# A hybrid attention and convolution layer on eight cores: other pieces, another order of products and earlier folds in the opening feed

### Which function is being tuned?

```python
xn   = rms_norm(x, norm_g)                       # x: 1 x 2048 x 1024, float32
proj = xn @ w_in
q, k, v, g_attn, b_gate, c_gate, h_in, g_conv = split(proj)
q, k = partial_rope(q), partial_rope(k)          # first 16 of 64 of each head
attn = sliding_window_sink_attention(q, k, v, sinks)   # window 128, 8 query heads, 2 key/value heads
y_attn = attn * silu(g_attn)
y_conv = b_gate * causal_short_conv(c_gate * h_in, conv_w) * silu(g_conv)   # width 3
out  = rms_norm(x + concat(y_attn, y_conv) @ w_out, final_g)
```

### Which lines change?

The first six items come in five pieces instead of eleven: K|V of k 0; K|V of k 1 to 3; Q of k 0 to 3; K|V of k 4 to 7; Q of k 4 to 7. x comes in four (k 0, 1, 2 to 3, 4 to 7), all started by SyncE, where ScalarE's queue had started the first. The splits go k by k within a piece (`SPLITS`, 16 steps). TensorE waits for the high parts, does high-by-high for all token blocks, then low x by high w, then high x by low w. ScalarE squares the halves of x after steps 7 and 11, and VectorE folds them after steps 9 and 13, where it had folded them after the feed. The rope table is loaded behind the last piece, as before.

```diff
@@ -66,8 +66,10 @@
 
 FIRST = 6
 
-PIECES = [(0, 1, 0, 2), (0, 1, 2, 6), (1, 2, 0, 2), (1, 2, 2, 6), (2, 4, 0, 2), (2, 4, 2, 6), (4, 6, 0, 2),
-          (4, 6, 2, 6), (6, 8, 0, 2), (6, 7, 2, 6), (7, 8, 2, 6)]
+X_PIECES = [(0, 1), (1, 2), (2, 4), (4, 8)]
+PIECES = [(0, 1, 0, 2), (1, 4, 0, 2), (0, 4, 2, 6), (4, 8, 0, 2), (4, 8, 2, 6)]
+
+SPLITS = [(i, k, j0, j1) for i, (k0, k1, j0, j1) in enumerate(PIECES) for k in range(k0, k1)]
 assert [kind for kind, _ in ITEMS[:FIRST]] == ["K", "V"] + ["Q"] * PAIRS
 LAST = 3
 assert all(kind == "O" for kind, _ in ITEMS[N - LAST:])
@@ -88,8 +90,9 @@
 LO_AHEAD = 3
 
 
-SQUARES_AFTER = {6: 0, 8: 1}
-SQUARE_SLOT = [2, 3]
+SQUARES_AFTER = {7: 0, 11: 1}
+HALVES_SLOT = 1
+FOLDS_AFTER = {9: 0, 13: 1}
 ROPE_TABLE_SLOT = 6
 SUM_SLOT = 6
 SUM_AT = 0
@@ -122,7 +125,7 @@
 assert all(ITEMS[s][0] != "O" for s in [*TURN_SLOT, *PV_SLOT, SUM_SLOT, SPREAD_SLOT])
 for slots in (Q_OUT_SLOT, Q_ROPE_SLOT, Q_TURN_SLOT, Q_HIGH_SLOT, Q_LOW_SLOT, QK_SLOT, TURN_SLOT, PV_SLOT):
     assert list(slots) == sorted(slots)
-assert K_OUT_SLOT <= V_HIGH_SLOT and SQUARE_SLOT[0] <= SQUARE_SLOT[1] and Q_ROPE_SLOT[0] >= K_ROPE_SLOT
+assert K_OUT_SLOT <= V_HIGH_SLOT and Q_ROPE_SLOT[0] >= K_ROPE_SLOT
 assert all("C" not in (a[0], b[0]) or a[0] != b[0] for a, b in zip(ITEMS, ITEMS[1:]))
 
 TH = 4
@@ -136,7 +139,6 @@
 WARM_UP = 12
 
 STEPS_ROPE = 4
-ROPE_AFTER = 10
 HALF = ROT_DIM // 2
 ROPES = TILES * 2 * ROT_DIM
 STEPS_CONV = CONV_K
@@ -253,7 +255,7 @@
 
         w_in_sbuf = [sem(f"w_in_sbuf{i}") for i in range(RAW)]
         w_piece_in = [sem(f"w_piece_in{i}") for i in range(len(PIECES))]
-        x_piece_in = [sem(f"x_piece_in{i}") for i in range(len(PIECES))]
+        x_piece_in = [sem(f"x_piece_in{i}") for i in range(len(X_PIECES))]
         g_in_in = sem("g_in_in")
         taps_in = sem("taps_in")
         sinks_in = sem("sinks_in")
@@ -395,12 +397,12 @@
 
             for i, (k0, k1, j0, j1) in enumerate(PIECES):
                 rows = slice(k0 * P, k1 * P)
-                if j0 == 0 and i:
-                    sp.dma_start(x[:, k0:k1], x_t[:, k0:k1]).then_inc(x_piece_in[i], 16)
+                if i < len(X_PIECES):
+                    x0, x1 = X_PIECES[i]
+                    sp.dma_start(x[:, x0:x1], x_t[:, x0:x1]).then_inc(x_piece_in[i], 16)
                 sp.dma_start(w_raw[:, j0:j1, rows], w_items[j0:j1, :, rows].rearrange("j p c -> p j c"))\
                     .then_inc(w_piece_in[i], 16)
-                if i == ROPE_AFTER:
-                    sp.dma_start(rope_raw, rope[0:ROT_DIM]).then_inc(rope_in, 16)
+            sp.dma_start(rope_raw, rope[0:ROT_DIM]).then_inc(rope_in, 16)
             for j in range(FIRST, RAW):
                 load_w(j)
             sp.dma_start(taps[:, :, :], taps_t).then_inc(taps_in, 16)
@@ -515,12 +517,11 @@
                     act.wait_ge(proj_done, j - SPLIT + 1)
                 act.activation(w_split[:, j % SPLIT, 0], w_raw[:, j % RAW], ACT.Copy).then_inc(w_hi, 1)
 
-            def split_piece(i):
-                k0, k1, j0, j1 = PIECES[i]
-                rows = slice(k0 * P, k1 * P)
+            def split_piece(s):
+                i, k, j0, j1 = SPLITS[s]
+                rows = slice(k * P, (k + 1) * P)
                 if j0 == 0:
-                    act.wait_ge(x_piece_in[i], 16)
-                for k in range(k0, k1) if j0 == 0 else ():
+                    act.wait_ge(x_piece_in[next(n for n, (_, x1) in enumerate(X_PIECES) if k < x1)], 16)
                     act.activation(x_hi[:, k], x[:, k], ACT.Copy, scale=g_in[:, k:k + 1])\
                         .then_inc(x_hi_done, 1)
                 act.wait_ge(w_piece_in[i], 16)
@@ -647,12 +648,11 @@
                 act.wait_ge(made, MADE.index(ITEMS[j]) + 1)
                 act.activation(mix_hi[:, tile], y[:, tile], ACT.Copy).then_inc(mix_hi_done, 1)
 
-            act.dma_start(x[:, 0:1], x_t[:, 0:1]).then_inc(x_piece_in[0], 16)
             act.dma_start(g_in[:, :], g_in_t).then_inc(g_in_in, 16)
             act.wait_ge(zeroed, 1)
             act.activation(ones[:, :], zeros[:, :], ACT.Exp)
             act.wait_ge(g_in_in, 16)
-            for i in range(len(PIECES)):
+            for i in range(len(SPLITS)):
                 split_piece(i)
                 if i in SQUARES_AFTER:
                     square_half(SQUARES_AFTER[i])
@@ -731,16 +731,16 @@
                 dve.tensor_tensor(w_split[:, j % SPLIT, 1], w_raw[:, j % RAW],
                                   w_split[:, j % SPLIT, 0].bitcast(F32), ALU.subtract).then_inc(w_lo, 1)
 
-            def split_piece(i):
-                k0, k1, j0, j1 = PIECES[i]
-                rows = slice(k0 * P, k1 * P)
-                for k in range(k0, k1) if j0 == 0 else ():
+            def split_piece(s):
+                i, k, j0, j1 = SPLITS[s]
+                rows = slice(k * P, (k + 1) * P)
+                if j0 == 0:
                     dve.wait_ge(x_hi_done, k + 1)
                     dve.scalar_tensor_tensor(x_lo[:, k], x[:, k], g_in[:, k:k + 1],
                                              x_hi[:, k].bitcast(F32), ALU.mult, ALU.subtract)\
                         .then_inc(x_lo_done, 1)
-                dve.wait_ge(w_hi_piece, i + 1)
-                last = i == len(PIECES) - 1
+                dve.wait_ge(w_hi_piece, s + 1)
+                last = s == len(SPLITS) - 1
                 dve.tensor_tensor(w_split[:, j0:j1, 1, rows], w_raw[:, j0:j1, rows],
                                   w_split[:, j0:j1, 0, rows].bitcast(F32), ALU.subtract)\
                     .then_inc(w_lo if last else w_lo_piece, FIRST if last else 1)
@@ -933,14 +933,13 @@
 
             dve.memset(k_st[:, 0].bitcast(F32), 0.0).then_inc(zeroed, 1)
             dve.wait_ge(g_in_in, 16)
-            for i in range(len(PIECES)):
+            for i in range(len(SPLITS)):
                 split_piece(i)
+                if i in FOLDS_AFTER:
+                    add_squares(FOLDS_AFTER[i])
 
             for s in range(N):
-                for i in range(2):
-                    if s == SQUARE_SLOT[i]:
-                        add_squares(i)
-                if s == SQUARE_SLOT[1]:
+                if s == HALVES_SLOT:
                     add_halves()
                 if s == ROPE_TABLE_SLOT:
                     copy_ropes()
@@ -1047,23 +1046,26 @@
         @block.tensor
         def _(pe):
             PASSES = ((0, 0), (0, 1), (1, 0))
+            FIRST_PASSES = ((0, 0), (1, 0), (0, 1))
 
             def first_products():
 
-                for i, (k0, k1, j0, j1) in enumerate(PIECES):
-                    if i < len(PIECES) - 1:
-                        pe.wait_ge(w_lo_piece, i + 1)
-                    else:
-                        pe.wait_ge(w_lo, FIRST)
-                    for k in range(k0, k1):
-                        pe.wait_ge(x_lo_done, k + 1)
+                for s, (_, k, j0, j1) in enumerate(SPLITS):
+                    pe.wait_ge(x_hi_done, k + 1)
+                    pe.wait_ge(w_hi_piece, s + 1)
+                    for n, (v, w) in enumerate(FIRST_PASSES):
+                        if v == 1:
+                            pe.wait_ge(x_lo_done, k + 1)
+                        if w == 1 and s < len(SPLITS) - 1:
+                            pe.wait_ge(w_lo_piece, s + 1)
+                        if w == 1 and s == len(SPLITS) - 1:
+                            pe.wait_ge(w_lo, FIRST)
                         for b in range(TILES) if j0 == 0 else range(1, TILES):
                             dst = kv_out[b] if j0 == 0 else q_out[b - 1]
-                            for n, (v, w) in enumerate(PASSES):
-                                mm = pe.matmul(dst, (x_hi, x_lo)[v][:, k, b * P:(b + 1) * P],
-                                               w_split[:, j0:j1, w, k * P:(k + 1) * P],
-                                               start=k == 0 and n == 0, stop=k == KT - 1 and n == 2)
-                    if k1 == KT:
+                            mm = pe.matmul(dst, (x_hi, x_lo)[v][:, k, b * P:(b + 1) * P],
+                                           w_split[:, j0:j1, w, k * P:(k + 1) * P],
+                                           start=k == 0 and n == 0, stop=k == KT - 1 and n == 2)
+                    if k == KT - 1:
                         mm.then_inc(proj_done, j1 - j0)
 
             def product(j, inside):
```

### What did one profiled run look like?

How to read it: one execution, slowest core, us unless ns; L and a number is a source line. 1 busy time by engine, 2 the same in 40 slices (tenths; PEclk the granted TensorE clock), 3 DMA queues, 4 the chain that set the end, 5 groups by cost and what they waited for, 6 DMA issues and landing times.

```text
span 130.3 us, 2677 instructions; the slowest of 8 cores (128.4 to 130.3 us)
## 1 busy us (share of the span) xinstructions
PE 119.1 (91%) x822; PEld 111.5 (86%) x822; DVE 92.9 (71%) x168; ACT 85.7 (66%) x180; POOL 29.0 (22%) x39
## 2 busy tenths in 40 slices
PE   4849999999999999999999999999999999999900
PEld 4648989898999999899999999999989888888900
DVE  1072576797498799998988895899659989903660
ACT  3173499627698959459896897489998674202460
POOL 3000000000502004000255069905682000000530
PEclk9999999999999999999999999999999999999995
DMA  1979999559999978633456337305896000000044
GB/s 28 200 176 231 357 320 307 175 164 253 323 312 332 264 292 213 239 89 125 148 174 220 109 151 185 142 0 200 255 282 239 0 3 3 0 5 0 0 161 161
DMA packets 11055, 22.27 MB, mean 171 GB/s; under 512 B 1424, under 2 KB 6288, under 8 KB 11040
## 3 DMA queue, kind: packets, MB, share of 16 engines
q1 hardware_dynamic: 10608, 21.76, 54.3%
q10 hardware_dynamic: 432, 0.33, 0.9%
HBM read 21.04 MB, written 1.05 MB: 170 GB/s over the span
## 4 chain that ended last, share of the span: by engine, by line
PE 81%; DMA 9%; SPq 2%; issue 2%; DVE 2%; ACT 1%; POOLq 0%; DVEq 0%; ACTq 0%
PE ps_proj L1085 44%; DMA w_raw<-in_w_items 9%; PE ps_s L1190 9%; PE ps_s L1063 7%; PE ps_t L1190 4%; PE ps_s L1152 3%; PE ps_o L1182 3%; PE ps_r L1190 2%; PE ps_o L1190 2%; SPq L400 2%; PE ps_t L1167 1%; PE ps_proj L1063 1%; PE ps_o L1063 1%; PE ps_t L1063 1%; DVE w_split L744 1%
## 5 line engine op out<-in xcount | busy, mean ns | idle before, releaser
L1085 PE MATMUL ps_proj<-x_hi,w_split 128*128 128x256 f32 (+1 forms) x320 | 61.0, 285 | 0.0
L1085 PEld LDWEIGHTS ps_proj<-x_hi,w_split 128*128 128x128 f32 x320 | 50.8, 190 | 0.1
L1085 PE MATMUL ps_proj<-x_lo,w_split 128*128 128x256 f32 (+1 forms) x160 | 45.2, 282 | 0.0
L731 DVE TENSOR_TENSOR w_split<-w_raw,w_split 128x1024 fp32r<-128x1024 f32 x28 | 34.5, 1237 | 0.7 <-ACT w_split L516 0.5
L516 ACT ACTIVATE w_split<-w_raw 128x1024 fp32r<-128x1024 f32 x28 | 29.1, 1054 | 4.9 <-PE ps_proj L1063 3.7
L1085 PEld LDWEIGHTS ps_proj<-x_lo,w_split 128*128 128x128 f32 x160 | 30.4, 190 | 0.2
L456 POOL TENSOR_TENSOR x<-x,r_all 128x256 f32<-128x256 f32 x4 | 5.5, 1380 | 30.2 <-DVE x L861 30.2
L744 DVE TENSOR_TENSOR w_split<-w_raw,w_split 128x512 fp32r<-128x512 f32 (+2 forms) x11 | 7.9, 736 | 5.7 <-ACT w_split L527 5.7
L1063 PE MATMUL ps_s<-w_split,x_hi 128*128 128x512 f32 x32 | 10.9, 424 | 0.3 <-DVE w_split L744 0.3
L527 ACT ACTIVATE w_split<-w_raw 128x512 fp32r<-128x512 f32 (+2 forms) x11 | 7.1, 659 | 3.6 <-DMA w_raw<-in_w_items 3.5
L739 DVE SCALAR_TENSOR_TENSOR x_lo<-x,g_in,x_hi 128x384 fp32r<-128x384 f32 x8 | 4.7, 615 | 6.5 <-ACT x_hi L524 6.5
(11 more groups left out here) (147 smaller groups left out, 229.3 us busy)
## 6 DMA issues: line engine op xcount, KB each, us to landing
w_raw<-in_w_items SPq DMA_DIRECT2D x30, 512.0 KB, 6.7
w_raw<-in_w_items SPq DMA_DIRECT2D x7, 256.0 KB, 9.8
x<-in_x_t SPq DMA_DIRECT2D x3, 384.0 KB, 10.5
x<-in_g_final SPq DMA_DIRECT2D x1, 512.0 KB, 5.2
q_rows<-in_x_own SPq DMA_DIRECT2D x1, 512.0 KB, 5.4
probs<-in_x_own SPq DMA_DIRECT2D x1, 512.0 KB, 4.8
out<-q_rows SPq DMA_DIRECT2D x2, 256.0 KB, 2.4
w_raw<-in_w_items SPq DMA_DIRECT2D x2, 128.0 KB, 5.3
```

Source lines behind the costliest of these rows:

```text
L731: dve.tensor_tensor(w_split[:, j % SPLIT, 1], w_raw[:, j % RAW], w_split[:, j % SPLIT, 0].bitcast(F32), ALU.subtract).then_inc(w_lo, 1)
L1085: mm = pe.matmul(bank(j), w_split[:, j % SPLIT, w, k * P:(k + 1) * P], (x_hi, x_lo)[v][:, k, W - n:], start=k == 0 and i == 0, stop=k == K ...
```

### How fast was the old version?

| | before |
|---|---|
| time, median of 3 | 131.94 us (131.8 to 143.96) |
| the profiled execution: its own time, its span | 131.82 us, 130.3 us |
| spans of the 8 cores | 128.4 to 130.3 us |
| PE busy | 119.1 us (91%) |
| DVE, ACT, POOL busy | 92.9, 85.7, 29.0 us |
| shares of the chain that ended last | PE 81%, DMA 9%, SPq 2%, DVE 2% |
| HBM read, written | 21.04 MB, 1.05 MB |

### What happened to the run time?

New time over old: 1.0209, so slower.

The changed kernel takes 135.93 us (median of 4 runs, 134.53 to 145.41) against 132.05 us before (131.8 to 143.96); the ratio is 1.0209, 95% interval 1.0143 to 1.0275. The ratio leaves out the runs in a slow state (143.96 us before; 145.41 and 136.75 us after, the latter with one single core at 135.2 us) and the medians keep them, hence the two do not match. It is slower. Whether by more or less than 2% stays open.

What follows compares the result with a forecast made beforehand. The prediction took TensorE to bound the kernel almost everywhere: 131.9 us, less 1.2 us for the earlier start, plus 0.2 us of waiting at the first Q piece, gives 130.9 us, range 129.5 to 132.6 us.

Steps and rivals of the forecast that it cites:

- TensorE bounds the kernel: Almost everywhere: the feed's products run from 8.45 to 31.18 us with one further wait of 0.29 us, then PE stays busy.
- the end moves by as much as the feed wins or loses: Behind the feed nothing gets cheaper and the order stays, so the feed's gain or loss should move the end equally.
- The gain of the start: Opening: high-by-high needs only high parts, there at about 7.45 us instead of 8.45; g_in about 0.4 us earlier; 1.2 us in all.
- what the change may lose lies at the first Q piece: Feed opening: Q of k 0 now needs the whole piece of four k, behind 2.4 MB of transfers; 0.2 us loss taken.
- The first Q piece itself: Q of k 0 to 3 in the feed: in at about 13 us near 300 GB/s, PE waiting 0.2 us.
- The strongest rival in the prediction: Transfers keep the old rate, Q of k 0 ready at 16.4 us, 2 us wait, then half pace: 133.5 us; no separate chance.
- TensorE runs at half pace until 13.5 us: Opening: about half pace kept until 13.5 us, so K|V of k 0 to 3, 36 matmuls, ends near 14 to 14.5 us.

### Why was the prediction wrong?

The main cause of the measured outcome: in the opening TensorE ran out of data. The change puts K|V of k 1 to 3 into one transfer of 384 KB and ahead of every Q; TensorE, which now starts on high parts alone at 5.75 us, is through with K|V of k 0 two microseconds later and waits. On the four cores with the longest spans (131.6 to 133.0 us) it waits 3.2 to 4.5 us in the feed, where the kernel before waited at most 0.8 us on any core, and loses 2.3 to 4.1 us at half pace, where it lost 1.4 to 2.8 us before. With the eleven pieces of before put back, and all else of the change kept, the kernel took 132.08 us against 132.49 us before (ratio 0.999, 0.9954 to 1.0026), where the change stands at 1.0209 (1.0143 to 1.0275).

Point by point:

- That TensorE bounds the kernel, and that the end moves by as much as the feed wins or loses: right only in part. In the change the feed ends 1.99 us later on the core of the trace, and the span is 2.7 us longer; the other 0.7 us lies behind the feed. On core 4, whose span of 132.5 us is the second longest, what follows the feed takes 100.9 us, where it took 98.9 to 99.4 us on every core before. Its rows show a second cost of the pieces:

```profile
34.31 1.06 ACT L518 ACTIVATE w_split<-w_raw 128x1024 fp32r<-128x1024 f32 x1 [5.40 <-DMA w_raw<-in_w_items]
...
35.48 1.23 DVE L731 TENSOR_TENSOR w_split<-w_raw,w_split 128x1024 fp32r<-128x1024 f32 x1 [2.27 <-ACT w_split L518]
...
36.62 0.25 DVE L768 COPY rope_rows<-ps_proj 128x96 f32<-128x96 f32 x1
37.02 0.36 PE L1087 MATMUL ps_proj<-x_hi,w_split 128*128 128x258 f32 x1 [1.10 <-DVE rope_rows L768]
```

  PE waits for VectorE's copy of the rope table, which stands behind the split of an item whose weights came late. They go into a buffer of the feed, which is free only when the last split of the feed is through. With a last piece of 1 MB and four splits that is 5.1 to 5.7 us after its landing, against 1.9 to 2.9 us before and 2.6 to 3.7 us with the old pieces put back alone, and so SyncE started the transfer at 25.2 to 29.0 us instead of 22.8 to 25.9 us. What this costs by itself was not isolated. Nor does an earlier end of the feed pay in full: with the old pieces and the early start the feed ended up to 2.3 us earlier and the time did not fall, as what followed the feed grew from 98.9 to 99.4 us to 99.1 to 101.1 us, with new waits of up to 1.3 us at the sums of squares and 1.7 us at the rope table's copy.
- The gain of the start, put at 1.2 us: the mechanism was right and the size too small. It is 2.70 us (8.45 to 5.75 us). The small transfer that scales x released ScalarE at 4.49 instead of 6.51 us, 2.0 us earlier where 0.4 was taken.
- **The step that failed** is the sentence that what the change may lose lies at the first Q piece. The wait for K|V of k 1 to 3 was put at nothing, without a reason. In the kernel before, Q of k 0 and of k 1 stood between the pieces of K|V and kept PE busy while those came; the core of the trace there had no wait between 8.45 and 18 us. The change takes that work away and brings the need for k 1 to 7.7 us and for k 2 to 13 us at the latest. The bytes that must have landed for K|V of k 1, itself included, are 896 KB in either kernel. They were in at 7.7 to 9.4 us before, when PE came to them only at 11.8 us and later, and at 8.3 to 10.8 us in the change; at 10.35 us on the core of the trace. x of k 2 was in at about the time at which it was in before (12.64 us against 12.44 us), only PE now needed it at once.
- The first Q piece itself: the forecast had it in at 13 us and took 0.2 us of waiting for it. It landed at 12.2 to 12.5 us on the four cores with the short spans and at 14.5 to 15.4 us on the others; the same bytes were in at 12.7 to 15.7 us before, so larger runs did not speed the opening on every core. It made no wait on core 0, which by then was behind it, and 0.3 us on four of the others. The strongest rival in the prediction, a wait of 2 us with half pace after it and 133.5 us, had the right kind of loss at the wrong piece.
- That TensorE runs at half pace until 13.5 us: mis-sized. On core 0 it lasted, with its waits between, until about 18 us, and the loss is 4.1 instead of 2.7 us. On the eight cores the loss is 2.3 to 4.1 us with waits of 3.2 us and more, and 0.8 to 2.2 us with waits of 1.9 to 2.6 us; part of it lies ahead of the wait, as on core 0 the first nine products already started 0.21 us apart. The cleanest case is core 6, whose nine products of K|V of k 0 ran at full pace before a wait of 4.50 us. Its stretches:

```profile
5.00:8.00 3.00, 1.91 (x12) 1.71 (x11) 0.75 (x2) 0.53 (x2) 0.00 (x0) 1.00 0.88 159
8.00:11.00 3.00, 0.00 (x0) 0.00 (x0) 0.62 (x1) 0.27 (x2) 0.00 (x0) 0.67 0.98 284
11.00:14.00 3.00, 2.58 (x12) 2.61 (x13) 1.89 (x5) 2.01 (x5) 0.00 (x0) 0.50 1.04 334
14.00:16.00 2.00, 2.00 (x12) 2.00 (x12) 1.07 (x4) 1.45 (x3) 0.00 (x0) 0.54 1.00 356
```

  The granted clock falls from 1.00 to 0.50 (2.4 to 1.2 GHz) during the wait and is still there three microseconds after the products resumed. The Trainium skill, "TensorE: Matmul & The Clock Gate", Part 1, says that "the default state is throttled, and activity releases the throttle". The trace agrees: 4.50 us without matmuls, then 0.50.
- That one core was read for eight. The time is that of the slowest core. In the profiled execution four cores of the changed kernel are at 127.4 to 128.6 us and four at 131.6 to 133.0 us, where all eight had been at 128.4 to 130.3 us. Which cores are slow changes from run to run, but some always were: each of the four runs had a core at 132.9 us or more. The average of the cores moved by 0.6 us, the maximum by 2.7 us.

What is shown and what is argued. Shown: the pieces and their order cost the time; splits, passes, folds and the early start together neither won nor cost, and were not tried apart. Shown too, by one execution of each kernel: transfers behind the piece explain only some 0.7 us of its lateness, as with all of them held back K|V of k 1 still began at 9.32 us on average instead of 10.05 us, and the kernel took 139.07 us. With K|V of k 1 as a transfer of its own, of 128 KB, its products began at 7.80 us on average, but the kernel still took 134.7 us (ratio 1.0164, 1.0055 to 1.0272): the wait moved to k 2. Argued from that and from the traces, and not tried: that the order, K|V ahead of all Q, weighs more than the size of the pieces; Q of k 0 put back alone would tell. How much of the loss the fallen clock makes, apart from the waits, is read from the sums per core (1.4 us more than before on core 0) and was not isolated: 15 matmuls of zeros put into the gap left 1.3 to 3.0 us of it open on six cores, and the kernel took 135.59 us.

The Trainium skill, "DMA: Bandwidth & Descriptors", section "Why a DMA increments its semaphore by 16 and not by 1", says that the engines of one transfer finish independently and the semaphore counts them. That fits what a piece of three k does here, on whose full count the kernel waits: nothing of it can be used before its last part is in, as K|V of k 1 was first split at 10.44 us. No run here shows the parts landing.

### What carries over to other kernels?

In an opening that lives on transfers, order the pieces by how much work each byte brings and when it is needed, and keep work that has arrived between two pieces of an operand that has not; a larger transfer delays its first part to its last. Write down for each piece when TensorE will want it, and not only for the largest one. Read every core: a mechanism that hits some of eight cores in each run costs as much as one that hits all, and an engine that starts earlier only moves the wait if the next data, the engine that prepares what follows or the transfer that waits for a free buffer stays where it was. A buffer that is freed by the last piece as a whole holds up the loads behind it until that piece is worked off.

### What did the runs show of the hardware that was not expected?

- The pace and the granted clock of the rows differ at the start. From 8 to 13 us of the kernel before, on the core of the trace, the granted clock reads 1.00, yet matmuls of 256 columns started 0.21 us apart, which is the pace of 1.2 GHz; later they start 0.12 us apart. The intervals between starts are the safer measure.
- The clock can fall after a wait is over: on core 1 of the kernel with 15 matmuls of zeros in the gap, products ran at full pace from 12.32 us and at half pace from 13.75 us, with no wait over 0.14 us between.
- The same program runs on every core, and yet the products with the same 384 KB piece began between 8.9 and 11.4 us. On the core of the trace of the kernel that held the later transfers back, it took 6.8 us from its issue, at a DMA share of 0.53 and below.
